# The order of the residual features over partitions in a two-layer mixer and expert step

## The diff under test

Chunk k, partition p of the residual now holds feature 128k+p. Weight tiles that were columns k, k+8, k+16, ... become 128 adjoining columns, in the mixer's output matmul, the shared expert's down matmul, the combine and the transposes of the input; the gather's weight tiles, which adjoined, now have a step of 8, because the expert weights stay as they were. The columns of the modulation matmuls are picked in runs of 32 instead of one run of 256. Norm weights and the modulation's bias come as rows and are turned by two transposes. The copies ahead of the output lose their step.

```diff
--- before.py
+++ after.py
@@ -187,6 +187,8 @@
         assert sc.at <= WORDS - 4 * P
         x_tok = cut(2 * D, (2, D), at=scratch_at)
         lbrow = cut(3 * P, (3, P), at=scratch_at + 4 * D)
+        norm_rows = cut(P, at=scratch_at + 4 * D + 4 * P)[0:40]
+        ada_rows = cut(P, at=scratch_at + 4 * D + 5 * P)[0:96]
 
 
         sc = Scratch(ring_at + PAIR_W, PAIR_W)
@@ -207,7 +209,7 @@
         neg_max = sc(2 * 8, (2, 8))
         row_sum = sc(2 * 8, (2, 8))
 
-        y_tok = cut(2 * D, (2, P, K), at=scratch_at + K * NT)
+        y_tok = cut(2 * D, (2, D), at=scratch_at + K * NT)
 
         ident = consts[:, C_ID:C_ID + P]
         mask_f = consts[:, C_MASKF:C_MASKF + P]
@@ -228,7 +230,7 @@
         cache_in, bias_in = sem("cache_in"), sem("bias_in")
         ready = sem("start_values_ready")
         x_ps, x_sb = sem("xT_in_psum"), sem("xT_in_sbuf")
-        lb_ps, lb_shift, lb_exp = sem("lb_in_psum"), sem("lb_shifted"), sem("lb_exp")
+        lb_ps, lb_shift, lb_exp = sem("vectors_in_psum"), sem("lb_shifted"), sem("lb_exp")
         cond_done = sem("cond_act_done")
         ada_ps, ada_turned, mod_done = sem("ada_in_psum"), sem("ada_turned"), sem("mod_done")
         sq_done, ssum, root = sem("squares"), sem("square_sums"), sem("root")
@@ -327,7 +329,7 @@
                 src = io["hgrn_w_in"][0, :, c:c + BLOCK]
             else:
                 src = io["na_w_qkv"][0, :, what[1] * BLOCK:(what[1] + 1) * BLOCK]
-            return src.rearrange("(p k) n -> p k n", p=P)
+            return src.rearrange("(k p) n -> p k n", p=P)
 
 
         rooms = [(n - stages0 + 3) % 5 for n in range(stages0)] + [5, 6, 3, 4, 0, 1, 2, 3, 4, 0, 7, 8]
@@ -361,19 +363,20 @@
             return a[:, GROUP * g:GROUP * (g + 1)].rearrange("p h (s t) -> p (h s) t", s=2)
 
         small = [
-            (norm_w[:, 0:4:2, :], io["norm1_w"].rearrange("l (p k) -> p l k", p=P)),
-            (norm_w[:, 1:4:2, :], io["norm2_w"].rearrange("l (p k) -> p l k", p=P)),
-            (norm_w[:, 4, :], io["final_norm_w"].rearrange("(p k) -> p k", p=P)),
+            (norm_rows[0:16], io["norm1_w"].rearrange("l (k p) -> (l k) p", p=P)),
+            (norm_rows[16:32], io["norm2_w"].rearrange("l (k p) -> (l k) p", p=P)),
+            (norm_rows[32:40], io["final_norm_w"].rearrange("(k p) -> k p", p=P)),
+            (ada_rows, io["ada_b"].rearrange("l (j p) -> (l j) p", p=P)),
             (gn_w, io["hgrn_gn_w"].rearrange("a d -> d a")),
         ]
         lb_router = [
             (lbrow[0:HEADS], io["hgrn_lb_logits"].rearrange("i (h d) -> h i d", h=HEADS)),
-            (router_w[:, 0], io["moe_w_router"][0].rearrange("(p k) e -> p k e", p=P)),
-            (router_w[:, 1], io["moe_w_router"][1].rearrange("(p k) e -> p k e", p=P)),
+            (router_w[:, 0], io["moe_w_router"][0].rearrange("(k p) e -> p k e", p=P)),
+            (router_w[:, 1], io["moe_w_router"][1].rearrange("(k p) e -> p k e", p=P)),
             (router_b[:, 0], io["moe_router_bias"][0:1].broadcast_to((P, E))),
             (router_b[:, 1], io["moe_router_bias"][1:2].broadcast_to((P, E))),
         ]
-        assert (len(small) + 1) * 16 == SMALL and len(lb_router) * 16 == ROUTE
+        assert len(small) * 16 == SMALL and len(lb_router) * 16 == ROUTE
 
 
         @block.sync
@@ -398,7 +401,7 @@
             def load_shared_gate_up(m):
                 for w, name in enumerate(("shared_w_gate", "shared_w_up")):
                     sp.dma_start(ws_gu[:, :, w * F:(w + 1) * F],
-                                 io[name][m].rearrange("(p k) f -> p k f", p=P)).then_inc(moe[m].sh_in, 16)
+                                 io[name][m].rearrange("(k p) f -> p k f", p=P)).then_inc(moe[m].sh_in, 16)
 
             def load_shared_down(m):
                 sp.dma_start(ws_dn, io["shared_w_down"][m].rearrange("(c p) d -> p c d", p=P))\
@@ -424,11 +427,7 @@
                                 load_down(m, j, h * 4 + 2 * j)
                 return more
 
-            for n in range(2):
-                load_stage(n)
-            sp.dma_start(ada_b.rearrange("p l j k -> p (l j) k"),
-                         io["ada_b"].rearrange("l (j p k) -> p (l j) k", p=P, j=6)).then_inc(s_small, 16)
-            for n in range(2, 5):
+            for n in range(5):
                 load_stage(n)
             for dst, src in lb_router:
                 sp.dma_start(dst, src).then_inc(s_route, 16)
@@ -800,11 +799,10 @@
             norm(4, None)
             for n in (0, 2):
                 act.wait_ge(yt_ps, n + 1)
-                copy(y_tok[:, n // 2, :, 0:4].rearrange("s p k -> s k p"),
-                     psum[:, n, :].rearrange("s (k p) -> s k p", p=P)).then_inc(yt_sb, 1)
+                copy(y_tok[:, n // 2, 0:BLOCK], psum[:, n, :]).then_inc(yt_sb, 1)
             act.wait_ge(yt_sb, 4)
             for a, name in enumerate(("out_prompt", "out_sample")):
-                act.dma_start(io[name][0], y_tok[:, a].rearrange("s p k -> s (p k)")).then_inc(y_out, 16)
+                act.dma_start(io[name][0], y_tok[:, a]).then_inc(y_out, 16)
 
 
         @block.vector
@@ -848,7 +846,7 @@
 
                 l, j = parts[n]
                 dve.wait_ge(ada_ps, 2 * n + 2)
-                dve.transpose(ada_cols[:, n % 2], psum[:, ada_bank(n), 0:2 * P].rearrange("p (i k) -> p k i", k=K))\
+                dve.transpose(ada_cols[:, n % 2], psum[:, ada_bank(n), 0:2 * P].rearrange("p (k i) -> p k i", k=K))\
                    .then_inc(ada_turned, 1)
                 dve.wait_ge(ada_turned, n + 1)
                 dve.tensor_tensor(mod[:, l, j], ada_cols[:, n % 2, :, 0:2],
@@ -884,13 +882,17 @@
                 dve.tensor_copy(xT[:, 2 * (n - 1):2 * (n - 1) + 4, T:NT],
                                 psum[:, n, :].rearrange("p (k t) -> p k t", t=T)).then_inc(x_sb, 1)
 
-            dve.wait_ge(s_small, SMALL)
+            dve.wait_ge(lb_ps, 1)
+            dve.tensor_copy(ada_b.rearrange("p l j k -> p (l j k)"), psum[:, 5, 0:96])
+            dve.tensor_copy(norm_w[:, 0:4].rearrange("p (l w) k -> p w l k", l=2),
+                            psum[:, 5, 96:128].rearrange("p (w l k) -> p w l k", w=2, l=2))
+            link(dve.tensor_copy(norm_w[:, 4], psum[:, 5, 128:136]))
             normed(0)
             modulation(0)
             modulation(1)
             gains_ready(0)
             norm(0, mod[:, 0, 0])
-            dve.wait_ge(lb_ps, 1)
+            dve.wait_ge(lb_ps, 2)
             link(dve.tensor_copy(lb, psum[:, 5, 0:3 * HEADS].rearrange("p (i h) -> p i h", i=3)))
             link(dve.tensor_tensor(lb_t, lb[:, 0], lb[:, 1], ALU.max))
             link(dve.tensor_tensor(lb_t, lb_t, lb[:, 2], ALU.max))
@@ -1266,8 +1268,7 @@
             norm(4, None)
             for n in (1, 3):
                 dve.wait_ge(yt_ps, n + 1)
-                dve.tensor_copy(y_tok[:, n // 2, :, 4:8].rearrange("s p k -> s k p"),
-                                psum[:, n, :].rearrange("s (k p) -> s k p", p=P)).then_inc(yt_sb, 1)
+                dve.tensor_copy(y_tok[:, n // 2, BLOCK:D], psum[:, n, :]).then_inc(yt_sb, 1)
 
 
         @block.tensor
@@ -1280,8 +1281,11 @@
             for n in range(4):
                 for i in range(4):
                     k = 4 * (n // 2) + i
-                    ins = pe.transpose(psum[:, n, i * T:(i + 1) * T], x_tok[:, n % 2, k::K], ident)
+                    ins = pe.transpose(psum[:, n, i * T:(i + 1) * T], x_tok[:, n % 2, k * P:(k + 1) * P], ident)
                 ins.then_inc(x_ps, 1)
+            pe.wait_ge(s_small, SMALL)
+            pe.transpose(psum[:, 5, 0:96], ada_rows, ident[0:96, 0:96])
+            pe.transpose(psum[:, 5, 96:136], norm_rows, ident[0:40, 0:40]).then_inc(lb_ps, 1)
             pe.wait_ge(ready, 5)
 
             def norm_sums(n):
@@ -1316,8 +1320,9 @@
                     pe.wait_ge(ada_turned, part)
                 for i in range(K // 2):
                     for c in range(4):
-                        ins = mm(psum[32 * c:32 * c + 32, ada_bank(part), 0:2 * P], cond_act[:, half * (K // 2) + i, :],
-                                 w[:, i, 2 * P * c:2 * P * (c + 1)], half == 0 and i == 0, half == 1 and i == K // 2 - 1)
+                        ins = mm(psum[32 * c:32 * c + 32, ada_bank(part), 0:2 * P].rearrange("p (k q) -> p k q", k=K),
+                                 cond_act[:, half * (K // 2) + i, :],
+                                 w[:, i].rearrange("p (k q) -> p k q", k=K)[:, :, 32 * c:32 * c + 32], half == 0 and i == 0, half == 1 and i == K // 2 - 1)
                 ins.then_inc(ada_ps, 1)
 
             for n in range(4):
@@ -1461,7 +1466,7 @@
                     for k in range(K):
                         for h in range(part * K // 2, (part + 1) * K // 2):
 
-                            ins = mm(psum[:, k // 2, (k % 2) * NT:(k % 2 + 1) * NT], late[:, h, k::K], src[:, h],
+                            ins = mm(psum[:, k // 2, (k % 2) * NT:(k % 2 + 1) * NT], late[:, h, k * P:(k + 1) * P], src[:, h],
```

(6 more changed lines are left out.)

## The program it belongs to

```
for l in range(2):
    shift, scale, gate (x2) = silu(cond) @ ada_w[l] + ada_b[l]
    h = rmsnorm(x, norm1_w[l]) * (1 + scale) + shift
    x = x + gate * mixer_l(h)                       # h @ w_in or h @ w_qkv, then ... @ w_out
    h = rmsnorm(x, norm2_w[l]) * (1 + scale2) + shift2
    combine = top-6 weights of sigmoid(h @ w_router)
    hid = silu(h @ w_gate[e]) * (h @ w_up[e])       # every expert e: 1024 -> 256
    x = x + gate2 * (sum_e combine[:, e] * (hid @ w_down[e]) + shared(h))
y = rmsnorm(x, final_norm_w)
```

## Baseline

| | before |
| --- | --- |
| median of 3 executions | 1541.43 us (1538.2 to 1541.7) |
| profiled execution, its own time | 1539.34 us |
| its span in the profile | 1537.5 us |
| TensorE matmuls busy | 1487.5 us (97%) |
| TensorE weight loads busy | 1058.5 us (69%) |
| VectorE busy | 463.2 us (30%) |
| ScalarE busy | 437.5 us (28%) |
| memory traffic over the span | 332 GB/s |
| granted clock, mean | 0.989 |

### Profiler output for the unedited kernel

One profiled execution on the slowest core, in us unless ns is written; L12 is line 12 of the kernel. 1 busy time (PEld: TensorE's weight loads), 2 busy tenths in 40 slices (PEclk: granted clock), 3 DMA queues, 4 the chain that ended last, 5 costly groups with the idle time before them and its releaser, 6 DMA issues.

```text
span 1537.5 us, 30930 instructions
## 1 busy us (share of the span) xinstructions
PE 1487.5 (97%) x13231; PEld 1058.5 (69%) x13231; DVE 463.2 (30%) x953; ACT 437.5 (28%) x1089; POOL 3.2 (0%) x17
## 2 busy tenths in 40 slices
PE   5999999999999999999999998999999999999996
PEld 3868669676766667676757858776767666676764
DVE  2244451522222222222223143612222222222224
ACT  2134331323232222223222031322232322222233
POOL 0000000000000000000000000000000000000000
PEclk8999999999999999999999999999999999999997
DMA  9976579489999999999998038559999999999970
GB/s 355 396 266 227 226 275 368 187 339 394 406 395 407 383 416 386 404 403 395 406 405 244 0 138 312 208 220 397 390 407 397 404 399 390 405 397 400 403 303 29
DMA packets 101443, 510.55 MB, mean 332 GB/s; under 512 B 11256, under 2 KB 19600, under 8 KB 52240
## 3 DMA queue, kind: packets, MB, share of 16 engines
q1 hardware_dynamic: 97440, 506.57, 83.5%
q10 hardware_dynamic: 3952, 3.24, 0.6%
HBM read 506.65 MB, written 3.15 MB: 332 GB/s over the span
## 4 chain that ended last, share of the span: by engine, by line
PE 93%; DVE 2%; ACT 2%; DMA 1%; SPq 1%; issue 0%; ACTq 0%; DVEq 0%
PE psum L1276 90%; PE psum L1603 1%; DMA arena<-in_hgrn_w_in 1%; SPq L387 1%; ACT arena L541 1%; DVE arena L829 0%; PE psum L1485 0%; ACT arena L770 0%; PE psum L1753 0%; DVE arena L831 0%; DVE arena L1170 0%; ACT arena L564 0%; DVE arena L1166 0%; ACT L552 0%; DVE arena L1244 0%
## 5 line engine op out<-in xcount | busy, mean ns | idle before, releaser
L1276 PE MATMUL psum<-arena 128*64 128x256 f32 (+10 forms) x12948 | 1456.5, 335 | 28.5 <-DVE arena L1170 6.8
L1276 PEld LDWEIGHTS psum<-arena 128*64 128x64 f32 (+3 forms) x12948 | 1028.5, 135 | 450.6 <-issue 240.4
L541 ACT ACTIVATE arena<-psum 128x512 bf16<-128x512 f32 (+5 forms) x546 | 195.9, 385 | 413.0 <-PE psum L1276 318.2
L1166 DVE TENSOR_TENSOR arena<-psum,arena 128x512 f32<-128x512 f32 x128 | 88.1, 688 | 315.8 <-ACT arena L541 315.8
L541 ACT ACTIVATE arena<-arena 128x512 bf16<-128x512 f32 (+1 forms) x144 | 87.6, 619 | 111.6 <-DVE arena L1166 109.0
L1170 DVE TENSOR_TENSOR arena<-arena 128x512 bf16<-128x512 f32 x128 | 88.7, 693 | 98.1 <-ACT arena L541 98.1
L703 ACT ACTIVATE arena<-psum 128x256 f32<-128x256 f32 x64 | 24.6, 385 | 299.0 <-PE psum L1276 299.0
L1159 DVE SCALAR_TENSOR_TENSOR arena<-arena,psum 128x256 f32<-128x256 f32 x64 | 30.8, 481 | 261.9 <-ACT arena L703 261.9
L1149 DVE COPY arena<-psum 128x192 f32<-128x192 f32 x128 | 39.8, 353 | 95.9 <-PE psum L1276 95.9
L874 DVE SCALAR_TENSOR_TENSOR arena<-psum,arena 128x128 f32<-128x128 f32 x64 | 17.8, 344 | 62.0 <-PE psum L1276 62.0
L548 ACT ACTIVATE arena<-arena 128x512 f32<-128x512 f32 x20 | 12.3, 629 | 72.8 <-DVE arena L874 71.8
(11 more groups left out here) (142 smaller groups left out, 293.5 us busy)
## 6 DMA issues: line engine op xcount, KB each, us to landing
arena<-in_moe_w_gate SPq DMA_DIRECT2D x64, 2048.0 KB, 9.7
arena<-in_moe_w_up SPq DMA_DIRECT2D x64, 2048.0 KB, 14.2
arena<-in_moe_w_down SPq DMA_DIRECT2D x64, 2048.0 KB, 11.0
arena<-in_ada_w SPq DMA_DIRECT2D x24, 2048.0 KB, 12.7
arena<-in_hgrn_w_in SPq DMA_DIRECT2D x10, 2048.0 KB, 13.6
arena<-in_na_w_qkv SPq DMA_DIRECT2D x6, 2048.0 KB, 16.9
arena<-in_hgrn_w_out SPq DMA_DIRECT2D x1, 4096.0 KB, 13.9
arena<-in_na_w_o SPq DMA_DIRECT2D x1, 4096.0 KB, 13.7
```

Source lines behind the costliest of these rows:

```text
L541: return act.activation(out, in_, ACT.Copy, **kw)
L1166: dve.tensor_tensor(y_rest[:, at], psum[:, 6 + half, :], y[:, j, 0, at], ALU.subtract)\
L1276: return pe.matmul(out, lhsT, rhs, start=start, stop=stop, skip_group_check=True, **kw)
```

## Measured

Slower: a run takes 3.1% more time than it did.

The changed kernel takes 1587.98 us (median of 4 executions, 1587.01 to 1589.21) against 1541.57 us of the kernel before in the same series (4 executions, 1538.2 to 1543.22). The ratio is 1.0306, with a 95% interval of 1.0291 to 1.0321: slower by 46 us.

A forecast was written before the change was run, and what follows sets the result against it. TensorE, with 93% of the chain of waits, was taken to set the end. 1541 us plus 98 (gather) minus 8 (combine) minus 3 (rest) gave 1628 us, range 1545 to 1665, with 0.79 for slower.

The forecast's parts named there:

- TensorE's order in the expert loop: Expert stages, 64 pairs: the next matmuls follow in TensorE's order, so the path carries all of the gather's added time.
- 48 ns more in the record of a load: Combine's stepped loads, recorded with 144 ns against 96 ns for adjoining gather loads: the difference is reading time the step costs.
- The strongest way out: Combine's 144 ns are only waiting, a step costs nothing: some 1533 us; faster by over 0.3% was given 0.14.
- The size of the gather's term: Gather in the expert stages: a load grows from 43 to some 75 ns, 1.5 us a pair, 98 us for 64 pairs.
- The combine's gain of 8 us: Combine in the expert stages: adjoining loads win at most some 5 ns a matmul, 0.1 us a pair, about 8 us.
- the f32 loads that lose their step: Mixer output and shared expert: stepped f32 loads become plain but sit behind long f32 matmuls; no separate size given.
- The start and the end: Vectors as rows plus two transposes, and output copies without a step: worth a few us either way.

## Afterwards

### Why the prediction was right in direction and too high in size

The kernel became slower because the gather's bf16 weight tiles are now read with a step of 8 elements (16 bytes). In the profile after, one such load is recorded with 158 ns instead of 96, and 48 loads fill 2.98 us instead of 2.08. Each of the 64 pairs of experts takes 16.60 us instead of 15.75 us, which is 54 us in all. That the step is the cause was shown by altering it alone, with the copies that fill the rows: the changed kernel with a step of 2 in place of 8 took 1534.78 us instead of 1587.98 us. The other way round, the kernel before with only the stepped gather had pairs of 16.61 us.

Point by point:

- **That TensorE's order in the expert loop sets the end** held. A pair grew by 0.85 us, its gather's loads by 0.90 us, and no wait on another engine took it up. The forecast also put nearly all of TensorE's 93% of the chain into the expert stages. That was too much (64 pairs of 15.75 us are 1008 of some 1430 us), but its sum doesn't use it.
- **That 48 ns more in the record of a load is reading time that the step costs** held. The strongest way out that the forecast named was that the combine's 144 ns were only waiting behind longer matmuls; it fell. After the change the same combine, with the same 256 columns, records its loads with 97 ns. Moving 112 instead of 96 columns behind the gather's stepped loads left the pair at 16.60 us, so the load is what the gather runs at. The Trainium skill, "TensorE: Matmul & The Clock Gate", section "Back-to-back issue gap", says that load and matmul, pipelined, both set the spacing of a stream. The run agrees that the two overlap, since 16 columns more cost nothing; that both set the spacing it doesn't show, for here the load alone did.
- **The size of the gather's term failed.** The forecast let a load's 43 ns grow to some 75 ns, 98 us in all; it grew to 62 ns, and the term was 54 us. The step that failed was to add most of the longer record to the spacing of the loads. But loads overlap, so 62 ns more in the record (96 to 158) became only 19 ns more in the spacing (43 to 62). The rows before gave a length under overlap, which doesn't tell the spacing. What an adjoining load would take with no matmul to wait for, and so how much of the longer load was hidden, no run shows.
- **The combine's gain of 8 us failed:** it was nothing. Its 24 matmuls took 2.7 to 2.8 us with either kind of load. The 5 ns a matmul that the forecast hoped to win were not the load's.
- **That the f32 loads that lose their step are hidden behind long matmuls failed,** to the good side. They were recorded with 323 ns before and 189 ns after in the mixer's output, and had left the load row idle for only 1.1 us of 32.9 us. The mixer's output gained 3.1 us per layer and the shared expert's down matmul 0.8 us: 7.8 us together, where start, end and these were given 3 us.
- **The start and the end** were worth a few us, as forecast, but of both signs: 3.7 us lost in the start, some 2 us won at the end. The start's loss came back in every run with the changed start; at the end the granted clock differed between the two profiled executions. Neither was isolated.

That the time fell within the stated range is due to the right mechanism and a wide range; the size of the main term was not foreseen. The forecast of 1628 us was 40 us too high: 44 us by the gather, less what the other terms missed in either direction. The 7.8 us of the f32 loads are in line with what is left once the gather is free of its cost: with a step of 2 or 4 the kernel took 1534.78 and 1533.76 us, under the 1540 us of the kernel before.

### What to carry to other kernels

When a layout trades adjoining against stepped weight tiles, ask of each matmul group what it moves behind one load. Compare the spacing of the loads with that of the matmuls, not the recorded length of a load. A tile may be stepped where the moving columns take longer than that spacing (256 bf16 columns, 112 ns a matmul, hid stepped loads that follow each other every 62 ns in the gather); it may not where they are few (96 columns, 43 ns, didn't). Try a smaller step before giving up a layout: 128 bf16 columns at a step of 2 or 4 cost nothing here, at 8 they cost 19 ns a matmul. And look at who writes such a layout, since the step that leaves the loads goes into the copies ahead of them.

### What the runs showed of the hardware that was not expected

The recorded length of a bf16 load of 128 columns grows with the step, and not at once: 96 ns adjoining, 98 ns at 4 bytes, 114 ns at 8 bytes, 158 ns at 16 bytes (the gather's own records). Whether the bytes or the 8 elements count, the runs don't separate. The Trainium skill, "SBUF — State Buffer", section "Door 1: The DMA port swizzle", tells of lines of 16 bytes and says that at least two hits per line are needed for full speed. That agrees with the free steps of 4 and 8 bytes and the dear one of 16. The same section of the Trainium skill gives 8 bf16 values as a stride that is free; here a step of 8 was the slow one, and the measurement decides. That such lines are the mechanism is the page's word; no run here shows it directly.

Copies that write single bf16 values apart are dear too. On ScalarE a 128x512 copy went from 596 ns to 2713 ns and on VectorE a subtraction of that size from 687 to 2600 ns where values were written 256 bytes apart. Runs of two values (4 bytes) were enough to bring the ScalarE copy back to 615 ns. Twelve slow operations per layer delayed TensorE's long work in an expert stage by 14.6 to 14.8 us. With the some 2 us that its first piece then lost at a lowered granted clock (0.82 against 1.00), they were worth 33 us in each of the two runs that had them.
